# A two-layer streaming encoder on one core: the mixer's depthwise convolution as 32x32 diagonal tiles on TensorE, attention results straight from PSUM to split halves

**Trace summary.** How to read it: one execution, slowest core, us unless ns; L and a number is a source line. 1 busy time by engine, 2 the same in 40 slices (tenths; PEclk the granted TensorE clock), 3 DMA queues, 4 the chain that set the end, 5 groups by cost and what they waited for, 6 DMA issues and landing times.

```text
span 1389.6 us, 24055 instructions
## 1 busy us (share of the span) xinstructions
PE 1266.4 (91%) x9033; PEld 1202.5 (87%) x9033; DVE 936.1 (67%) x1555; ACT 655.4 (47%) x1100; POOL 290.0 (21%) x214
## 2 busy tenths in 40 slices
PE   5999999999367899999989999999966689999998
PEld 4999999889255899999989999987964479999998
DVE  3766644779996676664476665466999957766543
ACT  3544444444365654444455444454335475544432
POOL 3000000546461610000020000035564425000000
PEclk9999999999757999999999999999985599999998
DMA  5454555523200435454535455553340023545451
GB/s 173 141 184 159 164 173 164 161 92 125 87 0 1 161 122 181 151 165 156 165 119 184 154 171 164 164 190 122 106 138 1 0 70 123 173 160 180 144 167 58
DMA packets 179540, 184.63 MB, mean 133 GB/s; under 512 B 6627, under 2 KB 174827, under 8 KB 179470
## 3 DMA queue, kind: packets, MB, share of 16 engines
q1 hardware_dynamic: 178030, 181.93, 40.6%
q0 software_dynamic: 1056, 1.62, 0.5%
q10 hardware_dynamic: 384, 0.13, 0.0%
HBM read 179.73 MB, written 3.93 MB: 132 GB/s over the span
## 4 chain that ended last, share of the span: by engine, by line
PE 68%; DVE 25%; ACT 3%; issue 3%; DMA 0%; DVEq 0%; SPq 0%; ACTq 0%
PE ps L1110 21%; PE ps L1112 20%; PE ps L1111 20%; DVE yc L950 6%; DVE score L866 2%; DVE acc L736 2%; DVE m L864 2%; DVE x L757 2%; DVE hl L722 2%; DVE upd L749 1%; DVE prob L981 1%; DVE prob L969 1%; DVE ropb L839 1%; PE ps L1340 1%; DVE proj L843 1%
## 5 line engine op out<-in xcount | busy, mean ns | idle before, releaser
L1110 PE MATMUL ps<-hh,wlo 128*128 128x288 f32 x1920 | 575.8, 300 | 19.2 <-DVE hl L722 10.1
L1111 PE MATMUL ps<-hl,whi 128*128 128x288 f32 x1920 | 567.6, 296 | 0.0
L1112 PE MATMUL ps<-hh,whi 128*128 128x288 f32 x1920 | 565.8, 295 | 0.0
L712 DVE TENSOR_TENSOR wlo<-raw,whi 128x1024 fp32r<-128x1024 f32 (+1 forms) x269 | 320.5, 1193 | 287.0 <-ACT whi L403 283.7
L403 ACT ACTIVATE whi<-raw 128x1024 fp32r<-128x1024 f32 (+1 forms) x336 | 347.4, 1035 | 236.5 <-PE ps L1112 213.2
L1110 PEld LDWEIGHTS ps<-hh,wlo 128*128 128x128 f32 x1920 | 361.2, 188 | 27.5 <-issue 14.2
L1112 PEld LDWEIGHTS ps<-hh,whi 128*128 128x128 f32 x1920 | 362.7, 189 | 0.0
L1111 PEld LDWEIGHTS ps<-hl,whi 128*128 128x128 f32 x1920 | 361.9, 188 | 0.6
L1050 POOL TENSOR_TENSOR wlo<-raw,whi 128x1024 fp32r<-128x1024 f32 x67 | 166.3, 2499 | 492.1 <-ACT whi L403 492.0
L1110 PE MATMUL ps<-ghi,wlo 128*128 128x288 f32 x704 | 208.4, 296 | 0.0
L1111 PE MATMUL ps<-glo,whi 128*128 128x288 f32 x704 | 207.7, 295 | 0.0
(11 more groups left out here) (202 smaller groups left out, 1186.5 us busy)
## 6 DMA issues: line engine op xcount, KB each, us to landing
raw<-in_ffn_w_up SPq DMA_DIRECT2D x88, 1024.0 KB, 5.1
raw<-in_ffn_w_down SPq DMA_DIRECT2D x32, 1024.0 KB, 5.1
raw<-in_w_in SPq DMA_DIRECT2D x24, 1024.0 KB, 5.2
raw<-in_ffn_w_down SPq DMA_DIRECT2D x16, 768.0 KB, 4.5
raw<-in_w_out SPq DMA_DIRECT2D x8, 1024.0 KB, 5.1
kc<-in_cache_k SPq DMA_DIRECT2D x2, 1024.0 KB, 8.1
vc<-in_cache_v SPq DMA_DIRECT2D x2, 1024.0 KB, 8.3
xrow<-in_x_prompt SPq DMA_DIRECT2D x1, 1024.0 KB, 5.4
```

The source lines that it names most:

```text
L712: dve.tensor_tensor(wlo[:, split_slot, 0:n, :], raw[:, raw_slot, 0:n, cols], whi[:, split_slot, 0:n, :].bitcast(F32), ALU.subtract).then_i ...
L1110: pe.matmul(out, wlo[:, slot, k, :], hi, start=start, stop=False)
L1111: pe.matmul(out, whi[:, slot, k, :], lo, start=False, stop=False)
L1112: return pe.matmul(out, whi[:, slot, k, :], hi, start=False, stop=stop)
```

**Starting point.**

| what | value |
|---|---|
| runs | 1391.97, 1392.56, 1392.8 us; median 1392.56 us |
| profiled execution | span 1389.6 us from the first to the last instruction (its own time is not listed apart) |
| PE / PEld busy | 1266.4 us (91%) / 1202.5 us |
| DVE, ACT, POOL busy | 936.1 (67%), 655.4 (47%), 290.0 us (21%) |
| mean granted clock of PE | 0.941 |
| chain that ended last | PE 68%, DVE 25%, ACT 3%, issue 3% |
| mixers | about 244 to 478 us, and again about 678 us later |

**Reference program.**

```python
def encoder_layer(x, pos, past, lw):
    x = half_step_ffn(x, ...)                       # SwiGLU, 1024 -> 2 x 2816 -> 1024
    h = rms_norm(x, lw['mix_norm_pre'])
    m, new_state = hybrid_mixer(h, pos, past, ...)
    x = x + rms_norm(m, lw['mix_norm_post'])
    x = half_step_ffn(x, ...)
    return x, new_state

def hybrid_mixer(h, pos, past, w_in, conv_w, conv_b, ln_g, ln_b, w_out):
    a, g, q, k, v, qi, ki, wi = split_cols(h @ w_in)     # a, g, q, k, v, qi: 512 columns each
    ...                                                  # rotary on q, k, qi, ki
    u = a * sigmoid(g); ext = concat([hist, u])          # hist: 30 rows
    y = depthwise_conv(ext, conv_w) + conv_b             # width 31, 512 channels
    conv_out = silu(layer_norm(y, ln_g, ln_b))
    score = einsum('th,ths->ts', wi, relu(einsum('thd,sd->ths', qi, ki)))
    idx = top_k(score, k)                                # 64 (prompt), 136 (sample) keys per query
    attn_out = softmax attention of q over the chosen keys
    mixed = concat([conv_out, attn_out]) @ w_out
```

**Change tried.** The mixer is written anew on all engines; the FFNs, the order of the in-projection's steps, the index scores and the second step of the output projection stay.

1. **Convolution on PE.** POOL spreads each tap's weights over a 32x32 diagonal (`dg`, four products per layer, in front of the layer's first FFN). PE then sums, for each tap, 16 products of 32 rows and 32 columns into banks 4 to 7: row group i goes to bank 4+i, tile j to partitions 32j. ACT copies the sums out with the bias. Channels come out in another order, so the convolution's parameters and the first 512 rows of w_out are loaded in that order (12 parameter loads instead of 9; four small loads and one large for each strip of w_out).
2. **Where it stands.** The convolution comes between steps 3 and 4 of the in-projection, its layer norm among the units of steps 4 and 5, its swish before the attention. The gate's products move into the top-k (rounds 8 and 12). Rotary is done in pairs of tiles. The low parts of step 5 and of the first output step move from POOL to DVE.
3. **Attention.** The minimum of the negated scores replaces maximum and negation. The sample heads' values are summed with tokens on partitions, divided when they are copied out, and turned. Results go from PSUM to hh (ACT) and hl (DVE) without y. The convolution's half of the output projection's first step is put into the loop (`conv_part`, at n = 4, 7, 8, 9).

```diff
# POOL
+                pool.wait_ge(x_ready, 8 * 3 * m + KD)
+                pool.wait_ge(par_ready, 2)
+                eye = stack[:].rearrange("p (o c) -> p o c", o=1).to_broadcast([P, TAPS, 32])
+                for ct in range(CT):
+                    w = taps[:, c:c + TAPS].rearrange("p (k o) -> p k o", o=1).to_broadcast([P, TAPS, 32])
+                    last = pool.tensor_tensor(dg[:, :, ct, :], w, eye, ALU.mult)
+                last.then_inc(dg_ready, 1)
...
-                with pool.Fori(1, 6) as i:
+                with pool.Fori(1, POOL_STEPS) as i:
                     step(u + 4, i)
-                for n in range(1, POOL_SUMS + 1):
...
# PE
+                def conv():
+                    pe.wait_ge(dg_ready, m + 1)
+                    pe.wait_ge(u_ready, m + 1)
...
+                    for k in range(TAPS):
+                        for i in range(4):
+                            r = slice(32 * i, 32 * i + 32)
+                            for j in range(CT):
+                                last = pe.matmul(bank(4 + i, slice(32 * j, 32 * j + 32), n=CO), dg[r, k, j, :],
+                                                 ext[r, j, k:k + CO], start=(k == 0), stop=(k == TAPS - 1))
+                    last.then_inc(conv_done, 1)
...
-                in_step(4)
+                conv()
+                in_unit(4, 0)
+                in_unit(4, 1)
+                conv_mean()
+                in_unit(4, 2)
+                in_unit(4, 3)
+                conv_var()
...
+                partners(5, Q, 6)
+                pe.wait_ge(croot_ready, m + 1)
+                partners(7, Q + 2, 4)
+                in_unit(5, 0)
+                in_unit(5, 1)
...
+                def conv_part(rel):
+                    pe.wait_ge(hl_ready, 8 * (4 * m + 2) + (5 if rel == 1 else 4))
+                    pe.wait_ge(lo_ready, uo + rel + 1)
+                    for k in range(CT):
+                        triple(bank(4 + rel), rel, k, hh[:, k, :], hl[:, k, :], k == 0, False)
# ACT
+                in_steps(2, {})
+                in_steps(3, {1: gate})
+                save_conv()
+                in_steps(4, {2: conv_squares, 3: conv_root})
+                in_steps(5, {2: conv_silu})
...
+                    act.activation(hh[:, 4 + hp, 0:SEQ], bank(2 + hp % 2, n=SEQ), ACT.Copy).then_inc(hh_ready, 1)
# DVE
+                top_k([...], {GLU_ROUND: gate, EXT_ROUND: gated})
...
-                        link(dve.tensor_tensor_reduce(prob[:, n % 2, a:b], logits, mask, HD ** -0.5, -3.0e38,
-                                                      ALU.add, ALU.max, stat[:, c + j:c + j + 1]))
+                        last = dve.tensor_tensor_reduce(prob[:, n % 2, a:b], logits, mask, -(HD ** -0.5), 3.0e38,
+                                                        ALU.add, ALU.min, stat[:, 8 * n + j:8 * n + j + 1])
# SP
+                            for j in range(4):
+                                sp.dma_start(raw[32 * j:32 * j + 32, q, 0:CT, :],
+                                             conv_rows[j][:, :, cols]).then_inc(wo_in[q], 16)
```

More of the change, by code:

```diff
@@ L56 @@
 U_LAYER = 2 * (U_UP + U_DOWN) + U_IN + U_OUT
[L57 to L66, removed]
+GLU_ROUND = 8
+EXT_ROUND = 12
+POOL_STEPS = 4
 SPAN0 = (0, P, T - P)
@@ L558, in mixer, with gate, save_conv @@
-                in_step(4, False)
-                products(0, 4)
-                in_step(5, False)
+                def gate():
+                    act.wait_ge(glu_r, m + 1)
+                    act.activation(proj[:, G * T:Q * T], proj[:, G * T:Q * T], ACT.Sigmoid).then_inc(sig_ready, 1)
+                def save_conv():
+                    act.wait_ge(conv_done, m + 1)
+                    for i in range(CT):
+                        act.activation(yc[:, i, :], bank(4 + i, n=CO), ACT.Identity,
+                                       bias=par[:, cvec(0, m, i):cvec(0, m, i) + 1]).then_inc(yc_ready, 1)
@@ new lines, in in_steps @@
+                def in_steps(i, after):
+                    for j in range(4):
+                        act.wait_ge(w_used, u + 4 * i + j + 1)
+                        act.activation(proj[:, (4 * i + j) * T:(4 * i + j + 1) * T], bank(j),
+                                       ACT.Copy).then_inc(proj_saved, 1)
+                        if i < 5:
+                            split_quad(u + 4, i, j)
+                        else:
+                            split_out(m, 0, j)
+                        if j in after:
+                            after[j]()
@@ new lines, in sample_hi, with save_att @@
+                def sample_hi():
+                    act.wait_ge(sTT_done, m + 1)
+                    for g in range(2):
+                        for odd in range(2):
+                            last = act.activation(*sample_out(hh, g, odd), ACT.Copy)
+                    last.then_inc(sh_ready, 1)
+                def save_att(hp):
+                    act.wait_ge(pv_done, 10 * m + 2 * hp + 4)
+                    act.activation(hh[:, 4 + hp, 0:SEQ], bank(2 + hp % 2, n=SEQ), ACT.Copy).then_inc(hh_ready, 1)
@@ L954, in mixer, with conv_dev @@
[L954 to L957 removed]
+                def conv_dev():
+                    dve.wait_ge(mu_done, m + 1)
+                    mean = bank(4, n=CO).rearrange("p (o t) -> p o t", o=1).to_broadcast([P, CT, CO])
+                    dve.scalar_tensor_tensor(out=yc[:], in0=mean, scalar=-1.0 / CC, in1=yc[:],
+                                             op0=ALU.mult, op1=ALU.add).then_inc(dev_ready, 1)
@@ new lines, in conv_mean, with conv_var @@
+                def conv_mean():
+                    pe.wait_ge(yc_ready, 4 * m + 4)
+                    for i in range(CT):
+                        last = pe.matmul(bank(4, n=CO), ones[:], yc[:, i, :], start=(i == 0), stop=(i == CT - 1))
+                    last.then_inc(mu_done, 1)
+                def conv_var():
+                    for i in range(CT):
+                        pe.wait_ge(csq_ready, 4 * m + i + 1)
+                        pe.matmul(bank(5, n=CO), ones[:], y[:, (i % 2) * CO:(i % 2 + 1) * CO], start=(i == 0),
+                                  stop=(i == CT - 1)).then_inc(csq_used, 1)
```

456 lines of the change are left out of this document (245 added, 211 removed).

**Forecast.** PE was taken as the busiest engine, with DVE, full of convolution taps, the bound in the mixers' attention. 1389.6 - 2 x 13.1 + 6.4 = 1369.8 us of span, plus 3.0, gave 1373 us; range 1352 to 1404.

**Effect.** New time over old: 0.9834, so faster.

Six runs of the changed kernel have a median of 1367.81 us (1365.04 to 1373.9), six of the kernel before, on the same chip, 1392.68 us (1391.97 to 1393.49). The ratio is 0.9834, with a 95% interval of 0.9817 to 0.9851: about 25 us less, nine times what a measurement can tell from no change. The forecast was 1373 us, and the range held. The changed kernel scatters more than the old one: 8.9 us between its fastest and its slowest run, where the old one has 1.5. The run with the profile is one of the two slowest (1373.15 us, span 1371.3).

The account below looks back on a forecast made before the run.

Parts of the forecast that it names:

- stop before the convolution: Each mixer: PE, out of work at 322.5, stands still 5.5 us until the gated product is ready at 328.
- convolution with its slow start: On PE, per layer: 16.6 us with sixteen tiles at once, 2 us for a lower clock, plus handovers, ending at 347.6.
- its end to the first logits: Convolution's end to attention's start: 36.3 us of PE work, a wait for V's last copy, 3.4 us more; logits at 391.0.
- first logits to the second half: Attention up to the output projection's second half: 56.7 us, including nine rounds of 4.35 us at the low clock.
- gain of a mixer: Output projection's second half starts at 447.7 instead of 460.81, so 13.1 us less per layer.
- start of the program: Three more parameter loads on ACT's queue cost nothing, as PE is busy with the input transposes meanwhile.
- diagonals, both layers: POOL building them at each layer's first FFN delays DVE and so PE: 6.4 us in all, bounds 0 and 10 each.
- sixteen tiles bring about ten: Rival, chance 0.10: convolution on PE gains 10.6 times, costs 25 us per layer; 1390 us, no change.
- break-even: Convolution time, about 26 us per layer, at which 2 x 9.9 us of gain are used up.
- sign of being wrong: The prediction is wrong if the convolution takes over 26 us, or the attention loop finds an unseen wait.
- attention stays at full clock: Rival, chance 0.14: PE's clock holds in the attention loop, nine rounds save some 11 us per layer; 1351 us.
- the wait behind the swish: Before the attention: the last V tile's copy waits on ACT behind the swish, 4.9 us from 382.2, coming at 387.5.

Follow-up runs that it names:

- half-columns run: Changed kernel with convolution taps 1 to 30 multiplying only 159 of 318 columns, with as many instructions; single run, 1368.96 us.

**Why the prediction came out right.**

It was right in sign and size, but the size is in part luck: two errors of its sum, 10 us too little and 6 us too much in each layer, went against each other, and so did two small ones. That the profiled run, 1373.15 us, meets the forecast of 1373 is luck as well; the median fell further. The forecast took 3.0 us from the span to the time, and the profiled run has 1.9.

| step (layer 0 unless said) | forecast | measured |
|---|---|---|
| stop before the convolution | 5.5 | 5.38 |
| convolution with its slow start | 19.6 | 29.5 |
| its end to the first logits | 43.4 | 42.7 |
| first logits to the second half | 56.7 | 50.5 |
| gain of a mixer | 13.1 | 10.3, layer 1 11.3 |
| start of the program | 0 | +2.4 |
| diagonals, both layers | 6.4 | about 0.9 |
| span | -19.8 | -18.3 |
| median of the runs | -19.6 | -24.9 |

**The convolution was mis-sized by 10 us.** "I take 16.6, since both directions overlap nearly fully" failed. The tiles do overlap: at the low clock 82 records come in 3.00 us, at the full one 128 in 3.16:

```profile
330.30:333.30 3.00, 3.00 (x82) 1.83 (x97) 0.50 1.02 340
343.10:346.26 3.16, 3.16 (x128) 2.02 (x128) 1.00 0.02 5
```

With 0.54 us for a product, and an estimate of twice that at half the clock, the first is worth 14.8 tiles at a time, the second 10.9. So the rival "sixteen tiles bring about ten" was right in size for a block: 31 taps at 0.79 us are 24.5 us. The Trainium skill ("TensorE: Matmul & The Clock Gate", section "Measured speedup vs the span model") gives 10.6 times for sixteen such tiles, by which an estimate was 25 us; the 10.9 of a block agrees with it. Up to 29.5 us, 2.9 are the pauses between the blocks, and the rest is mostly the slow start, 271 records at 31 ns each for 24.7 in a later block. That the total is set by the supply of instructions, and not by these tiles, the half-columns run shows: with blocks of 2.10 us layer 1 still took 28.45. The prediction touched this ("992 with as many weight loads must be issued in 16.6 us") and did not price it; none of its rivals had a total near 29.5 for this reason. Its break-even, about 26 us per layer (16.6 and 9.9, and with the 3 us of slow start and handovers in its sum 29.5), was reached, and its sign of being wrong, over 26 us, came; the kernel was faster nonetheless, because of the next two points.

**The attention was mis-sized by 6 us the other way.** "Ten turns ... nine rounds of 4.35 us" took the low clock for all of the loop. At 0.50 a round did take 4.36 us (turns at 415.92 and 420.28), at 1.00 it takes 2.80 (429.60 and 432.40 above), and the turns were at the low clock for 13.65 us only. The rival "attention stays at full clock", at 3.1 us a round, came half true here. It came wholly true in the runs with the extra products: 45.1 us from the first logits to the second half are 11.6 less than the forecast's 56.7, and the rival had "some 11 us per layer". The reason given for the return, the dense parts of the output projection, was wrong (the run with the parts behind the loop).

**The diagonals were over-priced.** "DVE falls behind by two POOL products, 4.6 us, and PE stands 3.3 us". DVE's two splits at the start of layer 1, from its timeline:

```profile
707.11 4.46 DVE L755 TENSOR_TENSOR wlo<-raw,whi 128x1024 fp32r<-128x1024 f32 x2 [1.91 <-ACT whi L416]
```

And PE's next tile, with the idle time ahead of it:

```profile
717.02 0.40 PE L1191 MATMUL ps<-hh,wlo 128*128 128x288 f32 x1 [0.63 <-DVE wlo L755]
```

The pair took 4.46 us for 2.43, one delay of 2.0, and PE stood 0.63; in layer 0 it was 4.09 us and 0.3. The mechanism fits, but by this delay only about one of the four POOL products was in the way.

**The parameter loads were not free.** "PE is busy with the input transposes meanwhile" held until 14.55; then PE waited 2.06 us for the last of six loads on ACT's queue. This is the cover whose end the prediction should have compared with the loads' landing.

**Right as put:** the stop, the 36.3 us of tiles, layer norm and partners (35.8, from 359.81 to PE's stop at 395.58), the wait behind the swish (forecast 3.6 to 3.7, measured 3.30), and that splits on DVE, the state's transposes and the small w_out loads show no wait on PE's path here.

**What to carry to other kernels.**

When many small instructions replace few large ones, price the instructions as well as the array: count them, weight loads included, and compare with what the trace shows of their supply; if the time does not move when the columns are halved, it is the instructions. Giving work to an idle engine (here taps to DVE) then gains more than a finer order of the same instructions. And where a loop's length hangs on the clock, price it at both levels and look at what PE does in the first turns.

**What the runs showed of the hardware that I had not expected.**

- PE's stream of 32x32 products came in blocks of 256 instructions, mostly 3.5 to 4.0 us apart (at most 5.4, in the run with two tiles ahead), whether PE needed 2.10 or 3.16 us for one; over the whole convolution 29.54 us / 1984 instructions = 14.9 ns each. Two tiles ahead of the stream did not make it shorter (29.60 us); with tiles within it 288 records came without a pause (6.87 us).
- Sixteen tiles of 318 columns were worth 14.8 at a time at the granted clock 0.50 and 10.9 at 1.00; half the columns took a block from 3.16 us to 2.10, not to 1.58.
- Four extra products of 128 columns in each of four turns kept the granted clock at 1.00 in eight loops of eight; the sixteen loops without them had 6.8 to 13.7 us at 0.50.
- A tap on DVE takes 0.47 us while POOL does nothing and took 2.16 beside POOL's splits of the weights (five taps in 10.82 us).
